# Layer 0 norm: adaLN vectors as per-channel columns, and modulation after the transpose

## The edit

The adaLN products are made the other way round: the weights of layer 0's w_ada are the stationary side, and silu of the two conditions is a moving operand of 2 columns, so each channel's scale and shift come out on that channel's partition (128 matmuls of 2 columns). The norm writes x times rstd in bf16 in one pass of VectorE; it is transposed, and HT is then multiplied by A0C and added to S0C in place, eight instructions for each block (one for each 128 channels). The first block is modulated in two halves, and its first matmul group waits for them by half. Tiles 0 to 3 are normed before the adaLN products land. Loads of x tiles 4 and 5, behind which come 6 and 7, wait for the first half of the convolution weights.

```diff
+    def dve_norm0(dve, t):
         dve.wait_ge(nm_rs, t + 1)
...
-        dve.scalar_tensor_tensor(xn0(t), xn0(t), RS[:, t:t + 1], A0[wsel(t)], op0=ALU.mult, op1=ALU.mult).then_inc(nm_t, 1)
...
-        dve.tensor_tensor(HB0[t % 2], xn0(t), S0[wsel(t)], op=ALU.add).then_inc(nm_hb, 1)
+        hb = HBF[t] if t < 4 else HB0[t % 2]
+        dve.tensor_scalar(hb, xn0(t), RS[:, t:t + 1], None, op0=ALU.mult).then_inc(nm_hb, 1)
+
+    def dve_modulate0(dve, b, k0, k1):
+        t0, tn = BLOCKS[b]
+        w = wsel(4 * b)
+        dve.wait_ge(nm_ev, min(4 * b + 4, NT))
+        for k in range(k0, k1):
+            m = dve.tensor_scalar(HT[:, k, t0:t0 + tn], HT[:, k, t0:t0 + tn], A0C[:, k, w:w + 1], S0C[:, k, w:w + 1],
+                                  op0=ALU.mult, op1=ALU.add)
+        m.then_inc(ht_md, 1)
...
     def pe_setup(pe):
-        for blk, w, bk in ADA:
...
-            pe.matmul(bank(bk), ONE32[0:1, :], ROWS32[0:1, blk // 2, (blk % 2) * 512:(blk % 2 + 1) * 512], start=True, stop=False)
-            if w == 0:
-                pe.wait_ge(d_pl[SLOT_OF[blk]], 16)
-            for k in range(KC):
-                m = pe.matmul(bank(bk), SCR[:, w * 8 + k, :], SLOT[SLOT_OF[blk]][:, k, :], start=False, stop=(k == KC - 1))
+        for i, blk in enumerate(ADA_ORDER):
+            pe.wait_ge(d_pl[SLOT_OF[blk]], 16)
+            for c in range(4):
+                o = 8 * (1 - blk // 2) + 2 * c
+                for k in range(KC):
+                    m = pe.matmul(bank(6 + blk % 2)[:, o:o + 2], SLOT[SLOT_OF[blk]][:, k, c * 128:(c + 1) * 128], SCB[:, k, :],
+                                  start=(k == 0), stop=(k == KC - 1))
             m.then_inc(ad_pe, 1)
-        for t in range(4):
-            pe_transpose0(pe, t)
+            if i == 1:
+                for t in range(4):
+                    pe_transpose0(pe, t)
...
     def sp_l0(sp):
+        sp.wait_ge(d_cg, 32)
         sp_x0(sp, 4)
...
     def pe_l0(pe):
-                if cc == 0:
-                    pe.wait_ge(nm_ev, min(4 * b + 4, NT))
+                if cc == 0 and b > 0:
+                    pe.wait_ge(ht_md, b + 2)
...
+                    if n == 0 and k % 4 == 0:
+                        pe.wait_ge(ht_md, 1 + k // 4)
...
     def dve_l0(dve):
             for i in range(5):
                 turn(5 * b + i)
                 if b == 0 and i == 0:
                     finish(0)
-                    dve_modulate0(dve, 8)
+                    dve_norm0(dve, 8)
                 elif i >= 1 and (b > 0 or i >= 2):
                     finish(5 * b + i - 1)
+                if i == (1 if b > 0 else 2) and b + 1 < 5:
+                    dve_modulate0(dve, b + 1, 0, KC)
```

More of the change, by code:

```diff
@@ L65, in __call__ @@
         return self.n
+V_SH, V_SC, V_NG = 16, 24, 40
 V_CB, V_LNG, V_LNB = 48, 52, 56
@@ L140, in build @@
     w_ada_d = [din("w_ada0", [D, 3072]), din("w_ada1", [D, 3072])]
-    ada0_rows_d = din("ada0_rows", [3, D])
     rows_b_d = din("rows_b", [8, 2, 512])
@@ L165, in build @@
     NJUNK = sb("NJUNK", [128, D], BF16)
-    ONE32 = sb("ONE32", [128, 128], F32)
     ident32 = sb("ident32", [128, 128], F32)
@@ L178, in build @@
     SC32 = sb("SC32", [128, 16], F32)
+    SCB = sb("SCB", [128, KC, 2], BF16)
+    SC1 = sb("SC1", [128, KC], F32)
+    A0C = sb("A0C", [128, KC, 2], F32)
+    S0C = sb("S0C", [128, KC, 2], F32)
     CCSC = sb("CCSC", [128, 256], BF16)
@@ L231, in build @@
     AR.off = a_qt
-    ROWS32 = AR.alloc([3, D], F32)
     VL = AR.alloc([128], F32)
     ROPE = AR.alloc([2, 96], F32)
+    HBF = [AR.alloc([D], BF16) for _ in range(4)]
+    assert AR.off <= a_glu
     AR.off = a_temps
     XEXTRA = [AR.alloc([D], F32), AR.alloc([D], F32)]
-    AR.off = a_temps + 14 * 1024
-    GBC = AR.alloc([D], F32)
     YTf = YT[:].rearrange("p c t -> p (c t)")
     SLOT = [YTf[:, 4096 * i:4096 * (i + 1)].rearrange("p (k n) -> p k n", k=KC) for i in range(4)]
-    SCR = YTf[:, 16384:18432].rearrange("p (a b) -> p a b", a=16)
     HB0 = [YTf[:, 0:1024], YTf[:, 1024:2048]]
-    S0X = YTf[:, 2048:4096].bitcast(F32)
-    A0X = YTf[:, 12288:14336].bitcast(F32)
     GROW = YTf[:, 14336:15360].bitcast(F32)
@@ L250, in build @@
     XS2 = [YTf[:, 8192:10240].bitcast(F32), YTf[:, 10240:12288].bitcast(F32)]
-    A0 = [GATE[:, 0, :], A0X]
-    S0 = [GATE[:, 1, :], S0X]
     SLOT_OF = {2: 3, 0: 0, 3: 2, 1: 1}
-    ADA = [(2, 0, 2), (2, 1, 6), (0, 0, 0), (0, 1, 4), (3, 0, 3), (3, 1, 7), (1, 0, 1), (1, 1, 6)]
-    HBS = [HB0[0], HB0[1], YTf[:, 3072:4096], YTf[:, 13312:14336]]
+    ADA_ORDER = [2, 0, 3, 1]
     d_x = [sem(f"xt{i}_landed") for i in range(4)]
-    first_halves = {}
     rope_built = []
@@ L262, in build @@
     d_pl = [sem(f"pool_slot{i}_landed") for i in range(4)]
-    d_rw, d_ar, d_cg = sem("rows32_landed"), sem("ada_slot_landed"), sem("conv_gate_weights_landed")
+    d_ar, d_cg = sem("ada_slot_landed"), sem("conv_gate_weights_landed")
     ad_w = sem("row_conditioning")
-    ad_pe, ad_s, ad_a, ad_g = sem("ada0_products"), sem("ada0_shift_out"), sem("ada0_scale_out"), sem("ada0_gain")
-    nm_sq, nm_ms, nm_rs, nm_t, nm_hb = sem("norm_squares"), sem("norm_meansq"), sem("norm_rstd"), sem("norm_scaled"), sem("norm_h")
+    ad_pe, ht_md = sem("ada0_products"), sem("ht_modulated")
+    nm_sq, nm_ms, nm_rs, nm_hb = sem("norm_squares"), sem("norm_meansq"), sem("norm_rstd"), sem("norm_h")
     nm_tr, nm_ev, nm_ed = sem("norm_transposed"), sem("ht_written"), sem("ht_written_by_dve")
@@ L295, in sp_x0 @@
         if t in (6, 7):
-            sp.wait_ge(ad_pe, 6)
+            sp.wait_ge(ad_pe, 3)
         elif t >= 4:
@@ L307, in act_square0, with x_bank @@
         act.activation(NJUNK[:], xn0(t), AF.Square, accum_out=SS[:, t:t + 1]).then_inc(nm_sq, 1)
+    def x_bank(t):
+        return 5 - t if t < 4 else 5
     def act_ht(act, n, t):
         act.wait_ge(nm_tr, n + 1)
-        bk = (4 if n == 1 else 5) if n < NT else 7
+        bk = x_bank(n)
         act.activation(HT[:, :, t * 128:(t + 1) * 128], bankb(bk).rearrange("p (k q) -> p k q", k=KC), AF.Copy).then_inc(nm_ev, 1)
@@ L319, in pool_rstd @@
         pool.tensor_tensor(RS[:, t:t + 1], MSQ[:, t:t + 1], NHB[:, 0:1], op=ALU.pow).then_inc(nm_rs, 1)
-    def dve_modulate0(dve, t):
+    def dve_norm0(dve, t):
         dve.wait_ge(nm_rs, t + 1)
-        if t == 16:
-            dve.wait_ge(ad_a, 4)
-            dve.wait_ge(ad_s, 6)
-        dve.scalar_tensor_tensor(xn0(t), xn0(t), RS[:, t:t + 1], A0[wsel(t)], op0=ALU.mult, op1=ALU.mult).then_inc(nm_t, 1)
-        dve.wait_ge(nm_t, t + 1)
-        if t >= 2:
+        if t in (4, 5):
+            dve.wait_ge(ad_pe, 2)
+        if t >= 6:
             dve.wait_ge(nm_tr, t - 1)
@@ L337, in pe_transpose0 @@
             pe.wait_ge(nm_ev, t)
[L338 to L343, removed]
+        hb = HBF[t] if t < 4 else HB0[t % 2]
+        bk = x_bank(t)
         for k in range(KC):
@@ L350, in sp_setup @@
         sp.dma_start(out=VL[0:NV, :], in_=vecs).then_inc(d_vl, 16)
-        sp.dma_start(out=ROWS32[0:1], in_=ada0_rows_d.rearrange("(o r) n -> o r n", o=1)).then_inc(d_rw, 16)
-        sp_x0(sp, 0)
+        for t in range(4):
+            sp_x0(sp, t)
         sp.dma_start(out=ROPE, in_=rope_d.rearrange("a p n -> p a n")).then_inc(d_rope, 16)
-        for t in range(1, 4):
-            sp_x0(sp, t)
         sp.dma_start(out=MASK32[:], in_=mask32_d).then_inc(d_cw4, 16)
@@ L381, in pe_setup @@
         pe.transpose(bank(0)[:, 0:NV], VL[0:NV, :], ident32[0:NV, 0:NV]).then_inc(su_pe, 1)
[L382 to L387, removed]
-        for blk, w, bk in ADA:
[L389 to L392, removed]
-            pe.matmul(bank(bk), ONE32[0:1, :], ROWS32[0:1, blk // 2, (blk % 2) * 512:(blk % 2 + 1) * 512], start=True, stop=False)
-            if w == 0:
-                pe.wait_ge(d_pl[SLOT_OF[blk]], 16)
-            for k in range(KC):
-                m = pe.matmul(bank(bk), SCR[:, w * 8 + k, :], SLOT[SLOT_OF[blk]][:, k, :], start=False, stop=(k == KC - 1))
+        pe.wait_ge(su_dve, 4)
+        for i, blk in enumerate(ADA_ORDER):
[5 more added lines that the diff above has]
+                                  start=(k == 0), stop=(k == KC - 1))
             m.then_inc(ad_pe, 1)
-        for t in range(4):
-            pe_transpose0(pe, t)
+            if i == 1:
+                for t in range(4):
+                    pe_transpose0(pe, t)
     def dve_setup(dve):
-        dve.memset(ONE32[:], 1.0).then_inc(su_dve, 1)
         dve.memset(ONESM[:], 1.0 / 512.0)
@@ L414, in dve_setup @@
         dve.wait_ge(su_act, 1)
[L415 to L438, removed]
+        dve.tensor_copy(SCB[:], SC32[:, 0:16].rearrange("p (w k) -> p k w", w=2)).then_inc(su_dve, 1)
+        o_dve(dve.tensor_scalar(SC1[:], VT[:, V_SC:V_SC + KC], 1.0, None, op0=ALU.add))
+        for t in range(4):
+            dve_norm0(dve, t)
         dve.wait_ge(d_rope, 16)
@@ L445, in dve_setup @@
         rope_built.append(k)
-        dve.wait_ge(ad_s, 2)
+        dve.wait_ge(o_dve.sem, k)
         dve.wait_ge(ad_pe, 1)
```

(33 more changed lines are left out.)

## The computation

```python
def rms_norm(x, g):                      # over the 1024 channels of a token
    y = x * lax.rsqrt(jnp.mean(x * x, axis=-1, keepdims=True) + EPS)
    return y * g

def adaln(cond, w, b):                   # cond: 1024, w: 1024 x 3072
    m = jax.nn.silu(cond) @ w + b
    return jnp.split(m, 3, axis=-1)      # shift, scale, gate

def layer_ab(x, xc, c, c_ctx, ...):      # x: 2048 x 1024, xc: 256 x 1024 (context)
    shift, scale, gate = adaln(c, w_ada, b_ada)
    cshift, cscale, cgate = adaln(c_ctx, w_ada, b_ada)
    h  = rms_norm(x, norm_g)  * (1 + scale)  + shift
    hc = rms_norm(xc, norm_g) * (1 + cscale) + cshift
    u  = h @ w_in                        # conv values and gates, q, k, v, z
    uc = hc @ w_in
    ...                                  # convolution, attention, output projection
```

## Where the time went without the edit

| | before |
|---|---|
| measured, median of 3 | 1106.09 us |
| span of the profiled execution, slowest core | 1098.3 us |
| spans of the 8 cores | 1078.3 to 1098.3 us |
| busy PE, DVE, ACT, POOL in the span | 967.1, 627.8, 705.1, 106.2 us |
| busy PE, DVE, ACT from 0 to 200 us | 163.3, 132.9, 109.3 us |
| L397, adaLN products, 64 matmuls | 18.2 us |
| L393, their bias rows, 16 matmuls | 10.7 us |

### One profiled run, no edit

The page is one execution under the profiler, slowest core; times in us unless marked ns, Lnnn a source line. Parts: engine busy times, 40 slices in busy tenths (PEclk is TensorE's granted clock), DMA queues, the critical chain, the costliest instruction groups (busy, mean ns, idle before and its releaser), DMA issues.

```text
span 1098.3 us, 20283 instructions; the slowest of 8 cores (1078.3 to 1098.3 us)
## 1 busy us (share of the span) xinstructions
PE 967.1 (88%) x6821; PEld 394.4 (36%) x6821; DVE 627.8 (57%) x1007; ACT 705.1 (64%) x938; POOL 106.2 (10%) x169
## 2 busy tenths in 40 slices
PE   4978988788999998999999978998999999988884
PEld 1343444522333332333444543433433333323331
DVE  4459786754244353425776773634226777875767
ACT  3256864598999998999687765121147676754422
POOL 7022200000000000000010120001000100001222
PEclk9999999989999998999999998998999999989987
DMA  9995454581021212410433473033220404044646
GB/s 178 172 202 114 86 94 70 87 156 44 9 51 42 51 41 51 79 40 5 134 131 115 137 177 99 30 29 41 47 29 1 58 1 68 1 97 77 154 106 239
DMA packets 59889, 91.85 MB, mean 84 GB/s; under 512 B 17639, under 2 KB 41703, under 8 KB 59661
## 3 DMA queue, kind: packets, MB, share of 16 engines
q0 software_dynamic: 41456, 38.47, 24.5%
q1 hardware_dynamic: 18334, 52.09, 15.0%
HBM read 96.18 MB, written 16.81 MB: 103 GB/s over the span
## 4 chain that ended last, share of the span: by engine, by line
PE 59%; DVE 12%; ACT 12%; issue 10%; DMA 5%; DVEq 1%; ACTq 0%; another core or an unknown queue 0%; POOL 0%; POOLq 0%; SPq 0%
PE PS L1768 6%; PE PS L874 6%; ACT ARENA L947 5%; PE PS L889 5%; PE PS L1128 4%; PE PS L1111 3%; PE PS L901 3%; PE PS L1668 3%; PE PS L1745 3%; PE PS L1429 3%; DMA YT<-w_ada 3%; PE PS L918 2%; PE PS L1180 2%; PE PS L1780 2%; PE PS L1800 2%
## 5 line engine op out<-in xcount | busy, mean ns | idle before, releaser
L947 ACT ACTIVATE ARENA<-PS 128x1024 bf16<-128x1024 f32 x292 | 274.1, 1050 | 13.3 <-PE PS L874 11.8
L1862 ACT ACTIVATE ARENA<-PS 128x1024 bf16<-128x1024 f32 (+1 forms) x112 | 108.2, 994 | 66.9 <-PE PS L1780 66.9
L874 PE MATMUL PS<-ARENA 64*128 64x512 bf16 x576 | 115.4, 393 | 11.7 <-ACT ARENA L947 7.9
L1768 PE MATMUL PS<-HT,W 128*128 128x512 bf16 (+1 forms) x416 | 95.8, 376 | 0.2 <-ACT ARENA L1840 0.2
L889 PE MATMUL PS<-ARENA 128*64 128x512 bf16 x584 | 93.7, 401 | 0.2 <-ACT ARENA L947 0.2
L874 PEld LDWEIGHTS PS<-ARENA 64*128 64x128 bf16 x576 | 31.9, 93 | 121.5 <-issue 121.5
L984 DVE TENSOR_SCALAR YT<-PS,VT 128x512 bf16<-128x512 f32 (+1 forms) x20 | 13.9, 696 | 101.4 <-PE PS L918 101.4
L1668 PE MATMUL PS<-W,YT 128*128 128x512 bf16 x256 | 61.7, 400 | 8.3 <-DVE YT L1913 4.7
L1128 PE MATMUL PS<-ARENA,YT 128*128 128x512 bf16 x288 | 65.5, 381 | 0.2 <-issue 0.2
L1111 PE MATMUL PS<-HT,W 128*128 128x512 bf16 (+1 forms) x320 | 65.0, 358 | 0.0
L1800 PE MATMUL PS<-ARENA 128*64 128x512 bf16 (+3 forms) x288 | 50.5, 350 | 15.8 <-DVE ARENA L1924 15.8
(11 more groups left out here) (230 smaller groups left out, 1581.9 us busy)
## 6 DMA issues: line engine op xcount, KB each, us to landing
YT<-w_ada POOLq DMA_DIRECT2D x12, 1024.0 KB, 12.0
XTB<-x SPq DMA_DIRECT2D x16, 512.0 KB, 5.3
xs<-ARENA SPq DMA_DIRECT2D x16, 512.0 KB, 3.1
out<-ARENA SPq DMA_DIRECT2D x12, 512.0 KB, 5.2
ARENA<-ARENA SPq DMA_DIRECT2D x64, 82.7 KB, 2.1
ARENA<-x SPq DMA_DIRECT2D x10, 512.0 KB, 4.8
ARENA<-ARENA SPq DMA_DIRECT2D x64, 65.8 KB, 2.0
W<-w_in POOLq DMA_DIRECT2D x4, 1024.0 KB, 16.2
```

Source lines behind the costliest of these rows:

```text
L874: m = pe.matmul(to, k, QT[64 * h:64 * (h + 1), p, b * 512:(b + 1) * 512], start=True, stop=True)
L947: act.activation(PTs[n % NPT], PSt[n % 2][:, :].rearrange("p (a n) -> p a n", a=2), AF.Exp, scale=0.125).then_inc(at_e, 1)
L1768: m = pe.matmul(bank(6 + f % 2)[:, 0:tn], Wn[:, k, w0:w0 + 128], HT[:, k, t0:t0 + tn], start=(k == 0), stop=(k == KC - 1))
L1862: act.activation(PT[n % 3][:, :, 0:used], PSt[n % 2][:, :].rearrange("p (h q) -> p h q", h=2)[:, :, 0:used], AF.Exp).then_inc(ne_a, 1)
```

## Expected

Bounds: the second weight half's arrival, then VectorE's loop from block 1. Arrival gain 0 to 1.5 us, tile 8's norm 0.5 to 1 us, and -0.4 to +0.4 us for each of blocks 1 to 3 gave about -2 us: 1104 us (1099 to 1109).

## On the chip

Change in run time: +0.45%.

The changed kernel took 1.0045 times as long as the kernel before, with a 95% interval of 1.0027 to 1.0062; 0.0045 of 1106 us is 5.0 us. It is slower, where about 2 us less was forecast.

What follows compares the result with a forecast made beforehand.

Steps and rivals of the forecast that it cites:

- the adaLN products' 28.9 us are worth nothing: Ahead of block 0: removing most of 28.9 us of TensorE work only lengthens its wait for the second half of the weights.
- an earlier arrival of this second half: In block 0: second half of the convolution weights, landing about 62.3 us behind a full DMA queue, comes 0 to 1.5 us earlier.
- x tiles 4 to 7, loaded later, bring little: During block 0's weight loads: these tiles still share the DMA engines with the weights; arrival gains only 0 to 1.5 us.
- the norm gets 2.0 us shorter: VectorE's loop from block 1 on: one tile's norm falls from 2.7 us to one pass of about 0.7 us.
- the modulation costs 1.6 to 2.4 us a block: Same VectorE loop, between the rotations: eight new instructions of 512 elements at 0.2 to 0.3 us each.
- the sum of the two: Blocks 1 to 3: shorter norm and added modulation together change each block by -0.4 to +0.4 us.
- block 1 gains 0.5 to 1 us: Ahead of block 1: tile 8's norm shortens by 2.0 us, counted only 0.5 to 1 us as TensorE's row product awaits weights.
- The named way to a slower kernel: In-place modulation at 0.69 us an instruction, 5.5 us a block: about 9 us slower, 1115 us; slower overall had chance 0.20.

## Looking back

### Why the prediction was wrong

About 1104 us, some 2 us less, was predicted; measured was a ratio of 1.0045, 5.0 us more. A row product, below, is one of the groups of eight matmuls in which TensorE makes the later adaLN rows (L476 in the changed kernel); the first two stand behind the first and behind the last pair of block 1's convolution groups.

**Main cause, shown.** The weights of the second row product are loaded only when the first row product is done, as both use one memory slot. The change starts block 1 later, so this load went out at 99.8 us instead of 96.5 (core 4), and TensorE, at the end of block 1, stood still for it for 1.2 to 6.0 us on cores 4 to 7 and came back at a reduced clock on three of the four (2.7 to 3.6 us for the product, against 1.9 us at the full clock). With memory of its own for these weights, loaded early, the changed kernel took 1.0009 of the kernel before instead of 1.0045: 0.36% or 4.0 of the 5.0 us. The reverse was seen too: the kernel before, with only this load held back (issued 6.4 us after the start of the first row product instead of 2.4 to 3.8 us), took 1.0056. (The intervals are 0.9986 to 1.0032 with the weights apart, 1.0027 to 1.0062 for the change and 1.0034 to 1.0077 for the load held back, so the share of 4.0 us is itself known only to about 3 us.)

The late issue is not all of that wait: the load itself took longer, 12.0 to 16.8 us from issue to landing on cores 4 to 7, against 8.4 to 13.1 us on the eight cores of the kernel before. On core 4 it was 13.7 instead of 10.8 us, and TensorE was ready for it at 110.94 us: with 10.8 us it would have landed at 110.6 us and hardly been waited for. There the first of the next x tile loads was issued 1.8 us behind it (at 101.58 us), where 6.5 us had passed before (103.06 us). That these loads slow it is likely, as they come just when it runs, but no run here shows it.

**That the adaLN products' 28.9 us are worth nothing: right.** Block 0 began at 47.87 instead of 50.04 us on core 4, now after a wait of 6.29 us for the first half of the convolution weights, and the wait for the second half ended at 62.6 instead of 62.2 us. The 0 to 1.5 us that the prediction counted for an earlier arrival of this second half did not come: the matmuls behind it began at 63.0 us in the middle of cores 4 to 7, against 62.5 us in the kernel before.

**That x tiles 4 to 7, loaded later, bring little: right.** Loading them some 6 us earlier again (issued from 42.1 instead of 47.7 us on core 4) left the ratio at 1.0051.

**That the norm gets 2.0 us shorter and the modulation costs 1.6 to 2.4 us a block: nearly right.** One norm takes 0.75 us instead of about 2.7 with its gap; eight modulations take 2.67 us, some 0.33 us each where 0.2 to 0.3 was put. The Trainium skill, VectorE: DVE Perf Modes, section "The TRN2 errata — SBUF-src ops pay a fixed extra latency per instruction", says that operations reading SBUF pay a fixed extra time for each instruction; the trace agrees in kind: 512 elements at 0.33 us are far more for an element than the 1416 ns of a 4096-element bf16 copy, though copy and modulation are different operations. From block 2 on the sum of the two came out near zero as forecast: from the third to the seventh row product core 4 took 69.1 us before (129.14 to 198.25) and 68.2 us after (134.10 to 202.26), and cores 5 to 7 took 68.6 to 69.8 us after.

**That block 1 gains 0.5 to 1 us: the step that failed.** The prediction set the shorter norm of tile 8 against "TensorE's row product waits there for its own weights, whose load starts only after the row product before it", and took this loop only as a cap on a gain. Ahead of block 1 no wait for VectorE is seen that a shorter norm could have ended: from 63 us to the start of block 1 what released TensorE was ScalarE or weights, on all eight cores of the kernel before (on core 4 the last wait was 1.99 us for ScalarE, L714). And the prediction missed two things. First, the modulation of block 1 is new work between VectorE's norm and TensorE's first matmul of the block: TensorE had been ready at 89.6 us and began at 91.2, after a wait of 1.64 us. With the clock at half behind it (granted clock 0.50 from 90 to 95 us against 0.71 before), the first row product came 3.3 us later. Second, a delay of the first row product goes on through the loop of product, issue and load, and the time that the shorter norms win inside block 1 can't pay it back: TensorE's own work from the first row product to the second now takes 13.4 us (measured where nothing is waited for) where 15.2 us passed before (core 4), while the loop takes 14.8 to 19.6 us on cores 4 to 7. The quicker TensorE only waits longer.

That is also why moving the modulation of block 1 into a stretch where VectorE was idle, which took the start wait away, gave back only a part (1.0032): the load was still waited for on six cores. With this move and the weights apart together the ratio was 1.0007 (0.9989 to 1.0025). So the change is worth nothing that these rounds can show even without these two delays; the forecast gain of 2 us (0.998) lies just outside that interval. Not shown is how much of the 5.0 us the slow clock makes by itself, and how much the longer transfer.

**The named way to a slower kernel** (in-place modulation at 0.69 us an instruction) did not happen. The kernel got slower by a way that the prediction did not name.

### What to carry to other kernels

Where a load waits for the use of its memory slot, the use, the issue and the transfer form a loop with a time of its own. If TensorE's path between two uses is about as long, less work between them wins little, and a delay of the first use is passed on: here 14.8 to 18.6 us passed between the two uses before, and the weights landed 11.2 to 15.8 us after the start of the first; after the change TensorE had 13.4 us of work there, and they landed after 14.4 to 19.3 us (cores 4 to 7). The transfer is no constant of the loop: started later, it took up to 17.6 us on some cores, and 8.3 us on others. Before new work is put ahead of a stage's first matmul, look up what is released by the products behind it; and where a change frees memory, spend it first on such a loop: here 8 KB a partition gave 4 us (known to about 3 us).

### What was not expected of the hardware

- The same load of row weights (2 MB read, 1 MB written) took from issue at 98.73 us to its use at 111.08 us on core 6, and from 100.75 to 117.91 us on core 5, in one execution of the changed kernel: 12.4 and 17.2 us (12.0 and 16.8 us to its landing). A wait that is near zero on one core is several us on another, and the slowest core sets the time.
- A short wait can cost more than itself. After 2.9 us of idling for those weights, core 4's eight matmuls of 512 columns took 3.51 us, against 1.89 where TensorE had not waited. The granted clock was 1.00 from 100 to 105 us and 0.52 over the slow product: the two levels of 2.4 and 1.2 GHz. It does not follow each time: with the second row's weights apart, core 1 waited 2.7 us for the fourth row's weights, and that product took 1.89 us. The Trainium skill, TensorE: Matmul & The Clock Gate, section "Wait — 56ns, not 53.3ns?", gives 426.7 and 215.7 ns between starts of 512-column matmuls at the two levels; the trace agrees, as groups of eight took 3.57 and 1.89 us, 1.7 us apart.
- A TensorE with little to do for 40 us (64 adaLN matmuls of 512 columns had become 128 of 2 columns, 0.99 us for 32) cost nothing by itself: block 0's first groups ran slowly (3.57 us for eight matmuls on cores 4 and 5, granted clock 0.50 on core 5), but that time fell into the wait for weights, which still was 5.49 us on core 4.
